# Another order of the steps in the two mixer stages of a two-block hybrid network

**Profile.** One profiled execution on the slowest core, in us unless ns is written; L12 is line 12 of the kernel. 1 busy time (PEld: TensorE's weight loads), 2 busy tenths in 40 slices (PEclk: granted clock), 3 DMA queues, 4 the chain that ended last, 5 costly groups with the idle time before them and its releaser, 6 DMA issues.

```text
span 1646.4 us, 34046 instructions
## 1 busy us (share of the span) xinstructions
PE 1608.9 (98%) x14280; PEld 1472.9 (89%) x14280; DVE 1299.0 (79%) x2121; ACT 1007.5 (61%) x1843; POOL 394.5 (24%) x304
## 2 busy tenths in 40 slices
PE   9999998999999999999999899999999999999997
PEld 7888998998898888888899899899888899999987
DVE  6887689977768886788778997876887676889964
ACT  6775448766547754676445777555775556466642
POOL 1673000000206741377200000021763100211110
PEclk9999999999999999999999999899999999999999
DMA  7766633412366656566562341245674643245442
GB/s 269 263 252 209 222 104 103 138 45 80 115 243 235 238 202 211 210 256 224 184 223 81 103 123 42 80 154 192 241 263 166 220 156 128 101 180 185 175 157 99
DMA packets 96233, 282.78 MB, mean 172 GB/s; under 512 B 7376, under 2 KB 61264, under 8 KB 73040
## 3 DMA queue, kind: packets, MB, share of 16 engines
q1 hardware_dynamic: 96080, 280.60, 48.2%
HBM read 279.53 MB, written 1.05 MB: 170 GB/s over the span
## 4 chain that ended last, share of the span: by engine, by line
PE 78%; DVE 11%; ACT 6%; DMA 2%; issue 1%; POOL 1%; SPq 0%; DVEq 0%; ACTq 0%; POOLq 0%
PE banks L512 25%; PE banks L513 13%; PE banks L504 8%; PE banks L506 7%; PE banks L505 7%; PE banks L1772 3%; DVE WL L475 3%; PE banks L1134 2%; PE banks L1136 2%; PE banks L1135 2%; DMA ring<-wst 2%; ACT ring L766 1%; ACT WH L470 1%; PE banks L1781 1%; DVE ringr L1089 1%
## 5 line engine op out<-in xcount | busy, mean ns | idle before, releaser
L475 DVE TENSOR_TENSOR WL<-ring,WH 128x2048 fp32r<-128x2048 f32 (+1 forms) x218 | 457.5, 2110 | 109.1 <-ACT WH L470 108.9
L512 PE MATMUL banks<-XNP,WH 128*128 128x512 f32 x1408 | 493.2, 396 | 2.1 <-DVE XNP L611 1.1
L470 ACT ACTIVATE WH<-ring 128x2048 fp32r<-128x2048 f32 (+1 forms) x222 | 378.9, 1715 | 56.2 <-PE banks L506 47.1
L513 PE MATMUL banks<-XNP,WL 128*128 128x256 f32 x1408 | 390.5, 277 | 0.0
L512 PEld LDWEIGHTS banks<-XNP,WH 128*128 128x128 f32 x1408 | 264.1, 188 | 63.1 <-DVE XNP L611 1.9
L974 POOL TENSOR_TENSOR HP<-G,HP 128x256 fp32r<-128x256 f32 x110 | 210.1, 1911 | 308.2 <-ACT HP L786 308.2
L512 PE MATMUL banks<-HP,WH 128*128 128x512 f32 x770 | 267.8, 392 | 1.5 <-POOL HP L974 1.4
L513 PEld LDWEIGHTS banks<-XNP,WL 128*128 128x128 f32 x1408 | 264.5, 188 | 0.0
L513 PE MATMUL banks<-HP,WL 128*128 128x256 f32 x770 | 215.2, 280 | 0.0
L512 PEld LDWEIGHTS banks<-HP,WH 128*128 128x128 f32 x770 | 144.6, 188 | 34.2 <-POOL HP L974 2.4
L504 PE MATMUL banks<-XNQ,WH 128*128 128x256 f32 (+1 forms) x544 | 156.2, 287 | 1.2 <-DVE XNQ L965 0.9
(11 more groups left out here) (529 smaller groups left out, 3701.7 us busy)
## 6 DMA issues: line engine op xcount, KB each, us to landing
ring<-wst SPq DMA_DIRECT2D x179, 1024.0 KB, 4.9
ring<-wst SPq DMA_DIRECT2D x80, 704.0 KB, 4.1
ring<-wst SPq DMA_DIRECT2D x104, 256.0 KB, 2.9
LP<-lp SPq DMA_DIRECT2D x1, 1872.0 KB, 7.1
LP<-lp SPq DMA_DIRECT2D x4, 448.0 KB, 5.6
ring<-wst SPq DMA_DIRECT2D x2, 512.0 KB, 5.8
X<-xin SPq DMA_DIRECT2D x2, 512.0 KB, 6.9
out<-X SPq DMA_DIRECT2D x4, 256.0 KB, 2.2
```

Source lines behind the costliest of these rows:

```text
L470: e.do.activation(WH[:, slot[q], 0:n], ring[:, slot_at(i), 0:n], ACT.Copy).then_inc(*w_act.up("high", q))
L475: e.do.tensor_tensor(WL[:, slot[q], 0:n], ring[:, slot_at(i), 0:n], WH[:, slot[q], 0:n].bitcast(F32), ALU.subtract).then_inc(*w_dve.up("lo ...
L512: e.do.matmul(b[:, :], WH[:, s, cols], x.rearrange("p s t -> p (s t)"), start=first, stop=False)
L513: return e.do.matmul(b[:, 0:T], WL[:, s, cols], x[:, 0, :], start=False, stop=last)
```

**Old kernel.**

| what | value |
|---|---|
| time, median of 3 | 1648.22 us (1647.68 to 1651.25) |
| the profiled execution, its own time | 1648.22 us |
| its span in the trace | 1646.4 us |
| TensorE matmuls busy | 1608.9 us, 98% |
| TensorE weight loads busy | 1472.9 us, 89% |
| VectorE busy | 1299.0 us, 79% |
| ScalarE busy | 1007.5 us, 61% |
| GpSimd busy | 394.5 us, 24% |
| mean granted TensorE clock | 0.987 of full speed |
| chain that ended last | PE 78%, DVE 11%, ACT 6%, DMA 2% |

**Reference program.**

```python
for l in range(DEPTH):                                     # DEPTH = 2
    x = x + FFN_HALF * swiglu(rms_norm(x, ffn1_norm[l]), ffn1_w_gate_up[l], ffn1_w_down[l])
    u = rms_norm(x, mix_norm[l]) @ w_in[l]                 # 1024 -> 5144
    u_ssd, u_ml, u_rw = jnp.split(u, [D_SSD_IN, D_SSD_IN + D_MLSTM_IN], axis=-1)
    y_ssd = ssd_mixer(u_ssd, ...)                          # Mamba-2, 16 heads, chunks of 128
    y_ml = mlstm_mixer(u_ml, ...)                          # xLSTM, 4 heads, chunks of 128
    y_rw = rwkv7_mixer(u_rw, ...)                          # RWKV-7, 8 heads, a scan over 256 tokens
    y = jnp.concatenate([y_ssd, y_ml, y_rw], axis=-1)
    x = x + y @ w_out[l]
    x = x + FFN_HALF * swiglu(rms_norm(x, ffn2_norm[l]), ffn2_w_gate_up[l], ffn2_w_down[l])
```

**Modification.** The table `MIXER_ORDER` is replaced. The steps are the same in number and content (a strand's own steps keep their order); only how the strands are interleaved differs, on all four compute engines and in both layers. In the new table `rwkv` begins at `proj` step 31 as before but takes its second step at step 40 in place of 32; `duo0` begins at `proj` step 62 in place of 66; and near the end the last steps of `ssd` stand ahead of the `ahead` steps, three of which come in a row.

```diff
@@ -197,15 +197,15 @@
 
 
 MIXER_ORDER = """
-proj*14 scan proj scan*2 proj*13 scan proj*3 rwkv proj scan*4 rwkv proj*3 rwkv*2 scan proj rwkv*2 scan proj scan
-proj*2 rwkv*2 scan proj scan proj*2 scan proj*2 rwkv scan proj*3 scan ssd proj*5 rwkv proj*2 scan proj ssd scan rwkv
-scan proj scan proj*2 scan proj*2 ssd scan proj*3 ssd rwkv scan*2 ssd proj rwkv proj rwkv scan proj ssd duo0 duo1 ssd
-scan duo0 proj duo0 duo1 scan ssd duo0 scan duo1 ssd proj duo0 duo1 scan*2 ssd duo0 duo1 scan*2 ssd proj duo1 proj ssd
-duo1 scan ssd proj scan duo1 ssd rwkv duo0 scan duo1 ssd scan proj*2 ssd duo1 scan proj scan duo1 ssd proj duo0 scan
-duo1 duo0 ssd scan duo1 ssd duo0 proj scan duo1 duo0 ssd duo1 duo0 duo1 ssd scan proj duo0 duo1 proj ssd duo0 duo1
-scan ssd proj duo0 proj duo1 duo0 scan proj*2 ssd duo0 duo1 duo0*2 scan ssd duo1 ssd duo0 duo1 scan ssd duo0 duo1
-ahead ssd duo0 ssd scan ssd duo1 duo0 duo1 proj scan ssd scan duo0 duo1 duo0 ssd duo0 scan ssd ahead fin*2 ahead ssd
-proj ahead ssd ahead proj fin ahead fin ahead proj ahead
+proj*15 scan*3 proj*16 rwkv scan*2 proj scan*4 proj*2 scan proj*5 scan proj rwkv proj scan proj*5 scan*2 ssd proj
+rwkv*2 proj rwkv*2 scan proj*2 rwkv*2 ssd rwkv scan proj rwkv proj*2 rwkv scan proj scan proj rwkv scan*2 proj scan
+proj*3 rwkv scan proj ssd proj*2 duo0 ssd proj ssd scan*2 proj duo0 rwkv proj*2 duo0 scan ssd duo1 ssd scan proj duo1
+ssd proj ssd duo1 duo0 proj scan duo1 duo0 ssd scan duo1 duo0 scan*2 duo1 proj duo1 ssd proj duo1 ssd scan duo1 scan
+duo0 ssd rwkv proj scan duo1 ssd proj scan ssd duo1 scan ssd proj ssd scan proj duo0 duo1 ssd scan duo0 scan duo1 ssd
+proj duo1 duo0 scan ssd duo1 proj duo0 scan ssd proj*2 duo1 duo0 duo1 ssd duo1 duo0 ssd scan proj duo1 duo0 proj scan
+duo0 scan proj*2 ssd duo0 scan duo0 duo1 ssd duo0 scan duo0 scan*2 ssd duo1 proj duo0 duo1 ssd ahead scan duo1 duo0
+ssd*2 duo1 duo0 scan duo1 ssd*2 duo0 duo1 duo0 ssd duo0 ssd proj*2 duo0 ssd ahead fin ssd fin ahead*3 scan fin ahead
+fin ahead*2
 """
```

**Predicted.** TensorE was taken to bound both mixer stages, busy 422.3 of 440 us. A 6 us gain less charges of 2 and 1 us made 3 us less, 1645 us, range 1632 to 1658 us.

**Effect.** Slower: a run takes 0.53% more time than it did.

With the new table the kernel takes 1660.7 us (1656.92 to 1662.76, 5 runs) beside 1649.6 us (1647.68 to 1655.58, 5 runs) with the old one. The ratio is 1.0053, 95% interval 1.0036 to 1.0070: slower by about 8.7 us. The ratio rests on more runs than these five (there are 22 of the new table), and it is smaller than the quotient of the two medians, which lie 11.1 us apart. The clock does not explain the difference: the seven runs of the new table with a mean granted TensorE clock of 0.985 took 1660.2 us on average, and five runs of the kernel before at the same 0.985, from those set beside the experiments, took 1651.9 us.

The account below looks back on a forecast made before the run.

Parts of the forecast that it names:

- the change can only move waits: Both mixer stages: no instruction is added or removed, so only TensorE's 17.7 us idle and lowered-clock time can move.
- the wait at 250 to 290 us: First stage before the head pairs: TensorE lacks 5.2 us of 40; eight more projection half-steps give it matmuls.
- half of 11.7 us of idle time and lowered clock: Windows ahead of the pairs, both stages: 5.2, 3.3 and up to 3.2 us, half taken back, 6 us gain.
- the crowding and the longer tail: Later RWKV steps where VectorE has little room, and thirteen first-pair steps behind the last projection matmul: 2 us charged.
- three output steps in a row: Stage ends: a possible wait there, charged 1 us, with no gain booked.
- The other side: Head pairs wait for delayed RWKV preparation; uncovered serial chain adds about 5 us per stage end, 1658 us; slower 0.34.

**Why the prediction was wrong.**

The main cause of the 8.7 us is that TensorE waits longer for VectorE and ScalarE inside the two mixer stages. Kernels with only a part of the new table show where. The new order ahead of the RWKV head pairs, followed by the old one, cost 0.33%, about 5.4 us; TensorE's idle time in the two stretches ahead of the pairs grew by 5.9 us with the new table. The new order from the pairs' fourth step on, behind the old one, cost 0.34%, of which 2.5 us came from the join; the 3 us left are an estimate for the order behind the pairs' start. The new order of only the end cost nothing (0.9987, 0.9972 to 1.0003).

**Right: the change can only move waits.** Instruction counts are equal and VectorE is busy for 1299.5 us, 1299.0 before.

**Right, and worth little: with more projection steps ahead of the second RWKV step the wait at 250 to 290 us shrinks.** TensorE's idle time there went from 5.2 to 3.1 us. A new wait is in what is left: the mLSTM steps now follow one another without RWKV steps between them, and TensorE stood for 2.2 us at an mLSTM matmul (L1310) until VectorE had finished the mLSTM's row step (L1477). With the RWKV steps put back early that wait is gone. In the second layer the corresponding 20 us went only from 3.3 to 3.2 us, at a granted clock of 0.91 in place of 0.84, and the 20 us behind them from 1.4 to 0.1 us.

**Wrong: the step that took back half of 11.7 us of idle time and lowered clock ahead of the pairs, 6 us, and booked it as a gain.** In its place the idle time ahead of the pairs grew by 5.9 us in the two stages. What was gained was given back within 20 us. VectorE was busy 19.4 of the 20 us from 290 to 310 us already with the old table. With the RWKV steps moved, two of them in a row hold VectorE from 289.13 to 295.09 us, and more RWKV and mLSTM steps stand between the next two splits of weights into low halves, at 295.09 and 302.36 us. TensorE waited 1.9 us for the second of these RWKV steps and 2.7 us for the low half, and its idle time in that window rose from 0.9 to 4.6 us, in the second layer from 0.7 to 4.6 us. With nothing but RWKV steps 2 to 9 put late in the old table the kernel took 1662.4 us, 0.65% more than before (1.0045 to 1.0084), and the same two waits came up, of 1.6 and 1.8 us in the first stage, beside one of 3.6 us where the moved steps used to stand and the old table waits 1.3 us. The Trainium skill, "Trainium Architecture — The Big Picture", section "Inside one NeuronCore", says that each engine has its own instruction stream and that they synchronize only through semaphores; the trace agrees, with VectorE running its steps in the table's order while TensorE stood for those 2.70 us.

**Under-sized: 2 us for the crowding and the longer tail together.** The crowding alone raised the idle time of that one window by 3.7 and 3.9 us. The longer tail is an estimated 3 us by the kernel with only the tail new. Its mechanism, thirteen steps of the first pair behind the last projection matmul in place of eleven, can cost that much: with two projection steps moved ahead in the old table, to make that difference, the kernel took 0.42% more (1.0024 to 1.0061), with a wait of 2.4 us for ScalarE's copy 2.7 us behind the last projection matmul. But that test also moved one step each of the second pair, the mLSTM and the Mamba-2 strand behind that matmul, and its tails are 29.1 and 27.4 us long where the new table's are 25.3 and 26.3. The new table's tails have no such long wait, only several of up to 0.9 us in the first stage and 1.5 us in the second. Its tails have 4.1 us more idle time than before, but with only the end in the new order they have 3.2 us more and the kernel is no slower. So where in its order the new table's tail loses the 3 us is not shown.

**Charged without need, small: 1 us for three output steps in a row.** The new order of the end alone cost nothing.

**The other side, as the prediction had it,** was that the delayed RWKV preparation makes the head pairs wait, so that the 64 x 64 chain is not covered at the stage's end, for 5 us a stage and 1658 us. That is not what happened. From the pairs' start to the last projection matmul TensorE's idle time grew by only 0.8 us in the two stages, the order behind the pairs' start costs its estimated 3 us also behind the old preparation, and that is 1.5 us a stage and not 5; the stretch ahead of the pairs, booked as the gain, brought the larger part. That 1658 us came near the measured 1660.7 us, which lies above the range, is luck.

**Open:** how the loss ahead of the pairs divides, and where the tail loses its part. Putting the RWKV steps back early in the new table gave nothing (1660.1 us): the waits for the RWKV step (L1617) and for the mLSTM's row step (L1310) went, and those for low halves grew from 2.9 to 6.1 us in the first stage. So the delay alone is enough to do the harm in the old table, and taking it away is not enough to undo it in the new one. That the new order of the projection and mLSTM steps makes the early place as dear is likely and not shown: that order was not run apart from the new tail.

**What to carry to other kernels.**

Where several strands share in-order engines, a step moved away from a wait can be paid for where it lands: before booking a gain, look at the engine that carries the moved step, in the window where it lands, and at what stands behind it in that engine's queue (here low halves of weights behind 6 us of RWKV work on a VectorE that was 97% busy). Independent matmuls are worth keeping between the last steps of a serial chain: moving two projection steps ahead of two steps of the chain cost 0.42% here. Idle time is not lost time one for one: 3.2 us more of it at the ends of the stages cost nothing. And a table need not split into good and bad moves: putting one strand back in the new table gained nothing, though moving that strand alone in the old one cost 0.65%.

**What was not expected of the hardware.**

The tails of the new table had more idle time and yet a higher granted clock than the old ones (0.90 and 0.85 after 0.83 and 0.78), so a lower clock is not what made them longer. The whole kernel's mean granted clock differs from run to run of one and the same program: a run of the kernel before took 1646.2 us at 0.991, another 1655.1 us at 0.982.
